# Closing gate groups bank by bank, and reading page logits before a low part

## The edit

The first and the last unit of each group of four go bank by bank: all 12 matmuls of a column block, then the next column block. In the last unit each of the first three banks signals when it is complete, and ScalarE takes four sigmoids of one bank each. In the next group's first unit each bank waits for its own sigmoid. The piece in the middle of such a unit comes between the second and third bank. VectorE's logits of both cached branches and the block selection now stand before the low part of their step, the selection one step earlier than it was; ScalarE's exponential moves one step earlier too, and the copies of the probabilities and the transposed outputs by one step each.

```diff
+    bank_done = sem("bank_done")
...
             if v % 4 == 3:
-                sp.wait_ge(sig_ready, v // 4 + 1)
+                sp.wait_ge(sig_ready, v + 1)
                 sp.dma_start(sig_dram.ap()[v // 4], sig[:, :, :]).then_inc(sig_saved, 16)
...
         def sigmoid(g):
-            e.wait_ge(unit_done, U_MIX + 4 * g + 4)
             if g:
                 e.wait_ge(sig_saved, 16 * g)
-            e.activation(sig[:, :, :], ps[:, 4:8, 0:TOK], ACT.Sigmoid).then_inc(sig_ready, 1)
+            for c in range(4):
+                if c < 3:
+                    e.wait_ge(bank_done, 3 * g + c + 1)
+                else:
+                    e.wait_ge(unit_done, U_MIX + 4 * g + 4)
+                e.activation(sig[:, c, :], ps[:, 4 + c, 0:TOK], ACT.Sigmoid).then_inc(sig_ready, 1)
...
+            if 2 * v == B_AT + 4 * NB + 4:
+                probs_b()
             gate_hi(v + 2)
             if 2 * v == B_AT:
                 exp_a()
                 probs_a()
-            if 2 * v == B_AT + 4 * NB + 2:
+            if 2 * v == B_AT + 4 * NB:
                 exp_b()
-                probs_b()
...
-            gate_lo(v + 2)
             if 2 * v == B_AT:
                 logits_a()
-            if 2 * v == B_AT + 2:
-                weights_a()
             if 2 * v == B_AT + 4 * NB:
                 logits_b(0)
                 logits_b(1)
-            if 2 * v == B_AT + 4 * NB + 2:
                 select_b()
+            if 2 * v == B_AT + 4 * NB + 4:
                 probs_b()
+            gate_lo(v + 2)
+            if 2 * v == B_AT + 2:
+                weights_a()
...
-            if 2 * v == OUT_AT + 2:
+            if 2 * v == OUT_AT + 4:
                 out()
...
-            if s == OUT_AT + 2:
+            if s == OUT_AT + 4:
                 outputs()
+
+        def unit_by_bank(no, v):
+
+            u, _, _, s = no
+            first, last, k0 = v % 4 == 0, v % 4 == 3, 4 * (v % 4)
+            e.wait_ge(lo_ready, u + 1)
+            for c in range(4):
+                if c == 2:
+                    piece(2 * v)
+                if first and v:
+                    e.wait_ge(sig_ready, v - 4 + c + 1)
+                cols = slice(c * P, c * P + P)
+                dst = ps[:, 4 + c, 0:TOK]
+                for r in range(SEG):
+                    e.matmul(dst, w_hi[s][:, r, cols], xn_hi[:, k0 + r, :], start=first and r == 0, stop=False)
+                    e.matmul(dst, w_hi[s][:, r, cols], xn_lo[:, k0 + r, :], start=False, stop=False)
+                    mm = e.matmul(dst, w_lo[s][:, r, cols], xn_hi[:, k0 + r, :], start=False,
+                                  stop=last and r == SEG - 1)
+                if last and c < 3:
+                    mm.then_inc(bank_done, 1)
+            mm.then_inc(unit_done, 1)
...
         for v in range(N_GATE):
-            if v and v % 4 == 0:
-                e.wait_ge(sig_ready, v // 4)
-            unit(unit_no(U_MIX, 16, 0, v), xn_hi, xn_lo, 4 * (v % 4), 1, v % 4 == 0, v % 4 == 3,
-                 between=lambda: piece(2 * v))
+            no = unit_no(U_MIX, 16, 0, v)
+            if v % 4 in (0, 3):
+                unit_by_bank(no, v)
+            else:
+                unit(no, xn_hi, xn_lo, 4 * (v % 4), 1, False, False, between=lambda: piece(2 * v))
             piece(2 * v + 1)
...
-                e.wait_ge(sig_ready, N_PROJ)
+                e.wait_ge(sig_ready, N_GATE)
```

## The program it belongs to

```python
z = jnp.einsum('ntd,de->nte', xn, w['w_in'])
gates = jax.nn.sigmoid(z[..., OFF_G:].reshape(N, T, N_BRANCH, D_MODEL))
# branch B, new tokens: blocks of 256 cached keys, top 3 by q.mean(k), then a softmax
s = jnp.einsum('nqhd,nbhd->nqhb', q, means)
idx = lax.top_k(s, 3)[1]
p = jax.nn.softmax(jnp.concatenate([s_sel, s_own], -1), axis=-1)
merged = sum(gates[:, :, b] * (o_b @ p_b) for b in branches)
```

## Where the time went without the edit

| what | value |
| --- | --- |
| median time | 2029.7 us |
| time of the profiled execution | 2032.5 us |
| its span in the trace | 2030.7 us |
| TensorE busy, share of the span | 1951.8 us, 96% |
| VectorE, ScalarE busy | 1045.5 us, 696.2 us |
| mean granted TensorE clock | 0.981 of full speed |
| sigmoid, one instruction on four banks | 1.132 us, 16 times |
| TensorE's wait for the window branch's exponential | 1.0 us, once |

### Profiler output for the unedited kernel

The page is one execution under the profiler, slowest core; times in us unless marked ns, Lnnn a source line. Parts: engine busy times, 40 slices in busy tenths (PEclk is TensorE's granted clock), DMA queues, the critical chain, the costliest instruction groups (busy, mean ns, idle before and its releaser), DMA issues.

```text
span 2030.7 us, 36137 instructions
## 1 busy us (share of the span) xinstructions
PE 1951.8 (96%) x15208; PEld 1882.3 (93%) x15208; DVE 1045.5 (51%) x1032; ACT 696.2 (34%) x559; POOL 68.3 (3%) x204
## 2 busy tenths in 40 slices
PE   8999996899998999999999999999999999999997
PEld 6999995798887888899999999999999999999997
DVE  6333334333434333335753676575575575575575
ACT  4333333334333222234334443333333333333332
POOL 0000002000000000000010020000000000000001
PEclk9999997899999999999999999999999999999998
DMA  7445522686775888546675345556566566566542
GB/s 276 163 165 164 192 78 72 197 247 206 260 239 162 274 278 274 185 158 245 241 241 167 122 146 166 167 176 222 196 211 222 196 211 222 196 212 216 201 162 63
DMA packets 194608, 395.53 MB, mean 195 GB/s; under 512 B 10761, under 2 KB 34337, under 8 KB 193035
## 3 DMA queue, kind: packets, MB, share of 16 engines
q1 hardware_dynamic: 189420, 358.88, 53.7%
q10 hardware_dynamic: 4567, 32.23, 3.8%
q0 software_dynamic: 528, 3.08, 0.5%
HBM read 374.37 MB, written 47.09 MB: 208 GB/s over the span
## 4 chain that ended last, share of the span: by engine, by line
PE 89%; DVE 6%; ACT 3%; issue 1%; DMA 0%; SPq 0%; ACTq 0%; DVEq 0%
PE ps L1792 27%; PE ps L1794 27%; PE ps L1793 27%; PE ps L1771 3%; DVE w_lo L1158 2%; ACT w_hi L801 1%; ACT sig L955 1%; PE ps L2088 1%; PE ps L2146 1%; PE ps L1800 0%; PE ps L1990 0%; DVE hc L1648 0%; DMA w_raw<-in_w_in 0%; PE ps L1776 0%; DVE m_T L1753 0%
## 5 line engine op out<-in xcount | busy, mean ns | idle before, releaser
L1158 DVE TENSOR_TENSOR w_lo<-w_raw,w_hi 128x2048 fp32r<-128x2048 f32 (+1 forms) x272 | 614.8, 2260 | 718.8 <-ACT w_hi L801 718.7
L1792 PE MATMUL ps<-xn_hi,w_hi 128*128 128x288 f32 x3104 | 927.1, 299 | 21.6 <-ACT sig L955 11.5
L1794 PE MATMUL ps<-xn_hi,w_lo 128*128 128x288 f32 x3104 | 918.9, 296 | 0.0
L1793 PE MATMUL ps<-xn_lo,w_hi 128*128 128x288 f32 x3104 | 917.8, 296 | 0.0
L801 ACT ACTIVATE w_hi<-w_raw 128x2048 fp32r<-128x2048 f32 (+1 forms) x272 | 514.3, 1891 | 935.4 <-PE ps L1794 925.4
L1792 PEld LDWEIGHTS ps<-xn_hi,w_hi 128*128 128x128 f32 x3104 | 586.4, 189 | 36.0 <-issue 16.4
L1793 PEld LDWEIGHTS ps<-xn_lo,w_hi 128*128 128x128 f32 x3104 | 586.5, 189 | 0.0
L1794 PEld LDWEIGHTS ps<-xn_hi,w_lo 128*128 128x128 f32 x3104 | 586.0, 189 | 0.0
L1794 PE MATMUL ps<-act_hi,w_lo 128*128 128x288 f32 x640 | 188.8, 295 | 0.0
L1793 PE MATMUL ps<-act_lo,w_hi 128*128 128x288 f32 x640 | 188.4, 294 | 0.0
L1792 PE MATMUL ps<-act_hi,w_hi 128*128 128x288 f32 x640 | 188.2, 294 | 0.0
(11 more groups left out here) (315 smaller groups left out, 1364.8 us busy)
## 6 DMA issues: line engine op xcount, KB each, us to landing
w_raw<-in_w_in SPq DMA_DIRECT2D x104, 1024.0 KB, 5.9
w_raw<-in_w_up SPq DMA_DIRECT2D x88, 1024.0 KB, 5.0
w_raw<-in_w_down SPq DMA_DIRECT2D x44, 1024.0 KB, 5.1
k_page<-in_cache_k SPq DMA_DIRECT2D x64, 256.0 KB, 3.2
v_page<-in_cache_v SPq DMA_DIRECT2D x64, 256.0 KB, 4.5
w_raw<-in_w_o SPq DMA_DIRECT2D x16, 1024.0 KB, 5.1
out<-in_cache_win ACTq DMA_DIRECT2D x32, 512.0 KB, 4.2
sig_dram<-sig SPq DMA_DIRECT2D x16, 576.0 KB, 3.2
```

The source lines that it names most:

```text
L1158: e.tensor_tensor(w_lo[s][:, 0:k, 0:n], w_raw[slot][:, 0:k, 0:n], w_hi[s][:, 0:k, 0:n].bitcast(F32), ALU.subtract).then_inc(lo_ready, 1)
L1792: e.matmul(dst, w_hi[s][:, r, cols], x_hi[:, k0 + r, :], start=first and r == 0, stop=False)
L1793: e.matmul(dst, w_hi[s][:, r, cols], x_lo[:, k0 + r, :], start=False, stop=False)
L1794: mm = e.matmul(dst, w_lo[s][:, r, cols], x_hi[:, k0 + r, :], start=False, stop=last and r == k - 1)
```

## Measured

The kernel now needs 1.1% less time.

The changed kernel takes 2006.37 us (median of four runs, 2003.26 to 2008.14) against 2029.57 us of the kernel before on the same chip. The ratio is 0.9885, with a 95% interval of 0.9865 to 0.9906, so 23 us less, 19 to 27 by the interval. The profiled execution of the kernel after took 2004.92 us, with a span of 2003.2 us; the span of before was 2030.7 us.

What follows compares the result with a forecast made beforehand. TensorE was taken to set the pace in the gate stage, its waits lying on the chain that sets the end. 14 + 8 + 2 + 1 + 0.7, about 26 us, turn 2029.7 into 2004 us, range 2000 to 2011 us.

Steps and rivals of the forecast that it cites:

- The boundaries between groups of four units: Gate stage, 15 group boundaries: 11.5 us of TensorE idle for the sigmoid plus 3 us of emptying and refilling; 14 us back.
- The page exponential: Gate stage, units 26 and 27: TensorE's one wait of 5.8 us costs more than that; some 8 us can go.
- Selection on VectorE ahead of a weight unit's low part: Logits and selection, estimated 6 us in all, delay unit 27's low part by about 1 us, still ahead of unit 27.
- The outputs: Gate stage: moving the transposed outputs takes off TensorE's 2.1 us wait, counted as 2 us.
- The small terms: Window logits taken early save 1.0 us; the shorter last sigmoid lets the projection stage start some 0.7 us sooner.
- Twelve matmuls in a row into one bank: 32 reordered units: 0.02 us more on each of 1,536 matmuls would cost 31 us, ending at 2035; held unlikely, slower 0.02.

## Review

### Why the prediction was right

The main cause: TensorE bounds the gate stage, the 64 weight units that end, four by four, in the sigmoids, and the change takes its waits away. The traces show 11.5 us of waits for a sigmoid, 5.8 us for the page exponential, 2.1 us for the transposed outputs and 1.0 us for the window exponential before, and none of them after. With the groups closed bank by bank and nothing moved the gate stage took 15.1 us less in the trace, with only the logits, selection, exponential and outputs moved 13.4 us, and with both 28.1 us; the kernel went from 2029.6 to 2006.4 us. Of the 28.1 us, 3.7 are the slow clock behind the two longest single waits: so much came back when TensorE was kept busy through them in the kernel before and no wait was taken away.

- **The boundaries between groups of four units, forecast at 14 us.** The 15 waits for the sigmoid were taken with a fifth of a us each for emptying and refilling TensorE. In the trace each of the seven boundaries without a piece of attention gave some 1.4 us (that at 689.72 us, for one: the work ahead of it comes 13.8 us earlier than in the kernel before, the work behind it 15.3 us), the other eight 0.2 to 0.8 us each, 4.2 us in all; together 14.1 us. The size and the mechanism hold. The reason given, that three of the four sigmoids fall inside the last unit, was more than is needed: with the sigmoid split and signalled by bank but the matmuls in the order of before the kernel took 2003.2 us, 27.2 us less than its kernel before. What matters is that a bank's wait ends with that bank's own sigmoid.
- **The page exponential, forecast at 8 us.** Between the last page scores and the products with the own values the kernel after is 31.0 - 21.3 = 9.7 us faster, of which one boundary is 1.4; 8.3 us are left. The forecast took the price from the length of the unit with the wait, 15.5 us against 6.4 for the one ahead of it, rather than from the wait of 5.8 us, and so included the slow clock without naming it. With TensorE kept busy by matmuls without use through the wait of the kernel before, about 2.2 of the 8.3 us came back: transposes of 1.20 instead of 2.18 us and eleven matmuls at 0.13 instead of 0.24 us.
- **Selection on VectorE ahead of a weight unit's low part, forecast at 6 us and 1 us of delay.** Logits and selection took 5.9 us, and the low part behind them started at 633.05 us, 0.5 us later than the unit's high part (630.61 us and 1.92 us long) allowed. It ended 1.4 us before TensorE needed it.
- **The outputs, forecast at 2 us: the term that was mis-sized.** Their transposes now come one step later; only the wait of 2.1 us was counted. Before, the fourteenth matmul behind the outputs' transposes starts 866.52 - 860.57 = 5.95 us after the last one ahead of them; in the kernel after, 849.11 - 847.04 = 2.07 us. That is 3.9 us: here too the clock stood at half behind the idle time of 2.12 us, with 0.24 us between matmuls, and with the wait filled by matmuls without use they came 0.13 us apart. What was seen at the longer wait was not carried over to the shorter one.
- **The small terms, forecast at 1 and 0.7 us.** The window exponential gave 1.25 us and the stage's end 0.7 us, since the projection's high part now waits for a sigmoid of 0.41 instead of 1.13 us: from the last gate matmul to the end of the second projection unit's low part 4.9 instead of 5.6 us.
- **Twelve matmuls in a row into one bank, named as the way to a slower kernel.** They start 0.13 us apart, as three in a row did, also while ScalarE reads another bank (from 674.33 us, for one). The Trainium skill ("PSUM — Partial Sum Buffer", section "Summary: rules for kernel authors") says to read a different bank from the one that matmuls write; the change keeps to that, and the trace shows no slower matmul.

The lines of the outputs, first of the kernel before, then of the kernel after (start us, us, engine, line, operation, idle before it):

```profile
860.57 0.29 PE L1794 MATMUL ps<-xn_hi,w_lo 128*128 128x288 f32 x1
862.98 0.48 PE L1771 MATMUL ps<-ident,ob 128*128 128x128 f32 x1 [2.12 <-DVE oa L1471]
...
866.52 0.30 PE L1793 MATMUL ps<-xn_lo,w_hi 128*128 128x288 f32 x1
...
847.04 0.29 PE L1800 MATMUL ps<-xn_hi,w_lo 128*128 128x288 f32 x1
...
849.11 0.29 PE L1799 MATMUL ps<-xn_lo,w_hi 128*128 128x288 f32 x1
```

The sum of 26 us lies between the 23 us of the medians (19 to 27) and the 28 us of the traces, and 2004 us is 2 us from the measured median. Some of that closeness is luck: the outputs were put 1.9 us too low, while the medians show 5 us less than the traces. The 5 us are put down to which executions were profiled, 2032.5 us before against a median of 2029.6, and 2004.9 us after against 2006.4; that is argued from the spread of the runs and not shown by a run of its own.

### What to carry to other kernels

When one engine is busy nearly throughout, add up its waits and look behind each of them: the price in a trace is the stretch from the last normal instruction before to the first normal one after, not the idle time alone. Where a consumer of several PSUM banks stands between two groups, let each bank have its own signal and its own wait; that alone hid the sigmoid here but for one wait of 0.7 us, without reordering a matmul. Work of an idle engine that the bounding one will wait for belongs ahead of work that is needed later, as long as the later work keeps its slack, here 1.4 us.

### What the runs showed of the hardware

In the gate stage TensorE's clock fell to 1.2 GHz with the waits of 5.8 and 2.12 us, and some twelve matmuls behind each started 0.24 us apart instead of 0.13. It did not fall with the waits of 1.22 us at the boundaries, where the matmuls are at 0.13 us again after the first. Matmuls without use that kept TensorE busy held the clock at 1.00 and gave back 3.7 us while what was waited for came as late as before. The Trainium skill ("TensorE: Matmul & The Clock Gate", section "What's actually happening") describes the low clock as the default that activity lifts; the trace agrees, with granted clocks of 0.52 and 0.58 behind the idle times and 1.00 behind the filled ones.

The length of the idle time alone does not settle it. Behind the gate stage the kernel after has two idle times of 1.96 us, ending at 937.36 and 961.81 us; these are the windows behind them (length us, busy us of PE, PEld, DVE, ACT and POOL, granted clock, DMA share, GB/s):

```profile
938.10:941.10 3.00, 3.00 (x25) 3.00 (x24) 2.87 (x3) 0.00 (x0) 0.00 (x0) 1.00 0.15 27
962.80:965.80 3.00, 3.00 (x15) 3.00 (x14) 2.87 (x3) 0.00 (x0) 0.00 (x0) 0.50 0.18 25
```

The first is at the full clock, the second at half. What else decides, no run shows, so the 3.9 us of the outputs are what this wait cost in this trace and not a price of every wait of 2 us.

A matmul of plain fp32, 128 by 128 on 128 columns, showed as two records of 0.11 us each, while a transpose of the same size showed as one; dummies priced by the transposes came out twice as long as the wait.
